# Convolution over four token phases with its LayerNorm inside the projection, query weights cast ahead, nine experts cast in layer 0

### What does this kernel compute?

```python
def conformer_conv(h, w_in, b_in, w_dw, b_dw, ln_g, ln_b, w_out, b_out):
    d = h.shape[-1]
    u = h @ w_in + b_in                                               # (B, L, 2D)
    y = u[..., :d] * jax.nn.sigmoid(u[..., d:])                       # GLU
    y = lax.conv_general_dilated(
        y, w_dw[:, None, :], window_strides=(1,), padding=[(CONV_WIDTH - 1, 0)],
        dimension_numbers=("NWC", "WIO", "NWC"), feature_group_count=d) + b_dw
    y = layer_norm(y, ln_g, ln_b)
    y = jax.nn.silu(y)
    return y @ w_out + b_out
...
    for layer in range(DEPTH):
        if layer < N_A:
            mix = conformer_conv(h, ...)
        else:
            q = rope_partial((h @ w_q[bi] + b_q[bi]).reshape(B, L, N_HEADS, HEAD_DIM), pos)
            att = swa_with_sinks(q, k_sh, v_sh, sinks[bi])
            mix = att.reshape(B, L, N_HEADS * HEAD_DIM) @ w_o[bi] + b_o[bi]
        h = layer_norm(ALPHA * h + mix, ln_mix_g[layer], ln_mix_b[layer])
        ffn = hier_moe(h, ...)
        h = layer_norm(ALPHA * h + ffn, ln_ffn_g[layer], ln_ffn_b[layer])
        if layer == N_A - 1:
            k_sh = rope_partial((h @ w_k + b_k).reshape(B, L, N_KV_HEADS, HEAD_DIM), pos)
            v_sh = (h @ w_v + b_v).reshape(B, L, N_KV_HEADS, HEAD_DIM)
    return h[:, N_META:]
```

### Which lines change?

The input of the convolution is written with its tokens split into four phases (token modulo 4). Transfers from SyncE's queue ("fold", 16 per block) bring four phases of 32 channels onto the 128 partitions, so one matmul serves four taps for four output phases: nine matmuls of 300 columns for 32 channels, 36 per block. Another 32 transfers per block ("unfold") bring the result back. The sums of LayerNorm are taken per block by matmuls, and the normalisation of a token tile is done inside the output projection, a tile ahead.

The key, value and query weights are cast to a bf16 copy in device memory during that projection, one cast of 1 MB per tile, and loaded as the last five expert tiles free their slots. Layer 0 casts nine experts ahead instead of eleven. The first expert's weights are loaded at the second last tile of the projection instead of the third. In layer 1, one cast in two of the attention stage moves to the output projection. The last combination has three buffers instead of two, and its first rows and LayerNorm vectors are loaded in freed expert slots.

```diff
-CVT = ([5 + (27 * i + 13) // 11 for i in range(11)], [5 + (27 * i + 13) // 8 for i in range(8)])
+CVT = ([5 + (27 * i + 13) // 9 for i in range(9)], [5 + (27 * i + 13) // 8 for i in range(8)])
...
+                if q == 2:
+                    prep(i + 1)
...
-            if i == 2:
+            if i == (len(tiles) - 2 if layer == 0 else 2):
+                X.add_slot(XS)
                 X.load(1)
+            each(i)
...
+    def convert_q(i):
+
+        src = wkv_d[:, i * 4096:(i + 1) * 4096] if i < 2 else wq_d[:, (i - 2) * 4096:(i - 1) * 4096]
+        S.copy(POOL, wbq[:, i * 4096:(i + 1) * 4096], src, f'cv{i % 2}', accw=[B_wbq[i // 2]])
...
+            if i >= N - NSLOT:
+                freed(i % NSLOT)
...
+    def fold(j):
+
+        (y, By), (t, Bt) = yb[j % 2], yp[j % 2]
+        first = True
+        for g in range(4):
+            for r in range(NS):
+                S.copy(SP, t[32 * r:32 * r + 32, g, :], y[32 * g:32 * g + 32, r, :], f'yp{j % 2}', reads=[By],
+                       writes=[Bt] if first else [], accw=[] if first else [Bt], cont=not first)
+                first = False
...
+    def unfold(j):
+
+        t, Bt = zp[j % 2]
+        first = True
+        for g in range(4):
+            for r in range(NS):
+                src = t[32 * r:32 * r + 32, g, :]
+                S.copy(SP, zcO[32 * g:32 * g + 32, j, r, :], src[:, TE // NS:NU], f'zp{j % 2}', reads=[Bt], accw=[B_zcO, B_zcE], cont=not first)
+                S.copy(SP, zcE[32 * g:32 * g + 32, j, r, :], src[:, 0:TE // NS], f'zp{j % 2}', reads=[Bt], accw=[B_zcO, B_zcE], cont=True)
+                first = False
...
+    def taps(j):
+        S.op(DVE, lambda e: e.tensor_tensor(out=diag[:], in0=cbv('i4').unsqueeze(1).broadcast_to([128, NS * NM * NS, 32]),
+                                            in1=wdp[:, j, :].unsqueeze(2).broadcast_to([128, NS * NM * NS, 32]), op=ALU.mult),
+             reads=[B_cb, B_wdp], writes=[Bdiag])
...
+    def conv(j, g):
+        t, Bt = yp[j % 2]
+        z, Bz = zp[j % 2]
         PC, Bpc = pC.get()
+        S.group(PE, [lambda e, m=m: e.matmul(PC[:, 0:NU], lhsT=diag[:, (g * NM + m) * NS:(g * NM + m + 1) * NS, :].rearrange("p s c -> p (s c)"),
+                                             rhs=t[:, g, m:m + NU], start=(m == 0), stop=(m == NM - 1)) for m in range(NM)],
+                reads=[Bdiag, Bt], writes=[Bpc])
+        S.op(ACT, lambda e: e.activation(out=z[:, g, :], in_=PC[:, 0:NU], func=AF.Identity, bias=cfv('bdwp', j * 4 + g)),
+             reads=[Bpc, B_cf], writes=[Bz] if g == 0 else [], accw=[] if g == 0 else [Bz])
...
+    def sums(j):
+
+        z, Bz = zp[j % 2]
+        S.op(DVE, lambda e: e.tensor_tensor(out=sq[:], in0=z[:], in1=z[:], op=ALU.mult), reads=[Bz], writes=[B_sq])
+        for P, Bp, t, Bt in ((P1, B1, z, Bz), (P2, B2, sq, B_sq)):
+            S.group(PE, [lambda e, g=g: e.matmul(P[:, 0:NU], lhsT=cbv('bones'), rhs=t[:, g, :], start=(j == 0 and g == 0), stop=(j == NJ - 1 and g == 3),
+                                                 skip_group_check=True) for g in range(4)],
+                    reads=[B_cb, Bt], writes=[Bp] if j == 0 else [], accw=[] if j == 0 else [Bp])
...
+        y, By = yb[j % 2]
+        for i, tg in enumerate(GROUPS):
...
+                u0, u1 = UP + c0 // NS, UP + c1 // NS
+                S.op(DVE, lambda e: e.scalar_tensor_tensor(out=y[:, :, u0:u1].rearrange("p s u -> p u s"), in0=PA[:, 0:n].rearrange("p (u s) -> p u s", s=NS),
+                                                           scalar=cfv('b1', j), in1=sg[:, 0:n].rearrange("p (u s) -> p u s", s=NS), op0=ALU.add, op1=ALU.mult),
+                     reads=[Bpa, Bsg, B_cf], writes=[By] if tg == G0 else [], accw=[] if tg == G0 else [By])
+                if tg == G0:
+                    S.op(DVE, lambda e: e.tensor_tensor(out=y[:, :, UP + 4:UP + 44], in0=y[:, :, UP + 4:UP + 44],
+                                                        in1=cfv('padmask').rearrange("p (u s) -> p s u", s=NS), op=ALU.mult),
+                         reads=[B_cf], writes=[By])
+            if i == 0:
+                if j == 0:
+                    taps(0)
+                if j > 1:
+                    sums(j - 2)
+            elif j > 0:
+                conv(j - 1, 2 * i - 2)
+                conv(j - 1, 2 * i - 1)
+        if j < NJ:
+            fold(j)
+        if j > 0:
+            unfold(j - 1)
+            if j < NJ:
+                taps(j)
+    sums(NJ - 1)
...
-    p12 = prot([6, 7, 0, 1])
-    for tg in GROUPS:
-        c0, c1 = tg
-        n = c1 - c0
-        P1, B1 = p12.get()
-        P2, B2 = p12.get()
-        S.group(PE, [lambda e, j=j: e.matmul(P1[:, 0:n], lhsT=ones, rhs=z[:, j, c0:c1], start=(j == 0), stop=(j == NJ - 1)) for j in range(NJ)],
-                reads=[B_cb] + [Bz[(j, tg)] for j in range(NJ)], writes=[B1])
-        for j in range(NJ):
-            vq, Bvq = bscr.get()
...
-        for j in range(NJ):
-            t1, Bt1 = fscr.get()
-            S.op(DVE, lambda e: e.tensor_tensor(out=t1[:, 0:n], in0=z[:, j, c0:c1], in1=st_mean[:, 0:n], op=ALU.subtract), reads=[Bz[(j, tg)], B_mean], writes=[Bt1])
-            t2, Bt2 = fscr.get()
-            S.op(DVE, lambda e: e.scalar_tensor_tensor(out=t2[:, 0:n], in0=t1[:, 0:n], scalar=cfv('clng', j), in1=st_rstd[:, 0:n], op0=ALU.mult, op1=ALU.mult),
-                 reads=[Bt1, B_rstd, B_cf], writes=[Bt2])
-            S.op(ACT, lambda e: e.activation(out=hbcol(j, c0, c1), in_=t2[:, 0:n], func=AF.Silu, bias=cfv('clnb', j)),
-                 reads=[Bt2, B_cf], writes=[HB[tg]] if j == 0 else [], accw=[] if j == 0 else [HB[tg]])
...
+    def norm(i):
...
+        for q in range(4):
+            t, Bt = ntmp.get()
+            tv = t[:, :, 0:n].rearrange("p j (s u) -> p j s u", s=NS)
+            st = [P[:, 256 + k * 128:256 + k * 128 + n].rearrange("p (s u) -> p s u", s=NS).unsqueeze(1).broadcast_to([128, 4, NS, m]) for k in range(2)]
+            S.op(DVE, lambda e: e.tensor_tensor(out=tv, in0=zc[:, 4 * q:4 * q + 4, :, uz:uz + m], in1=st[0], op=ALU.subtract), reads=[Bzc, Bp], writes=[Bt])
+            S.op(DVE, lambda e: e.tensor_tensor(out=tv, in0=tv, in1=st[1], op=ALU.mult), reads=[Bp], writes=[Bt])
+            for k in range(4):
+                j = 4 * q + k
+                S.op(ACT, lambda e: e.activation(out=hbcol(j, c0, c0 + n).rearrange("p (u s) -> p s u", s=NS), in_=tv[:, k], func=AF.Silu,
+                                                 bias=cfv('clnb', j), scale=cfv('clng', j)),
+                     reads=[Bt, B_cf], writes=[BH[i]] if j == 0 else [], accw=[] if j == 0 else [BH[i]])
+
+    norm(0)
+    norm(1)
...
+    lgall, Blg = mixer_out(0, TILES0, lambda kc, c0, n: hbcol(kc, c0, c0 + n), lambda c0, i: BH[i], wout, B_wout, bsp, B_bsp,
+                           lambda i: xe_d[TILES0[i][0]:TILES0[i][0] + TILES0[i][1], :], [], 0, X, convert_q, lambda i: norm(i) if i > 1 else None)
...
-    wkv, B_wkv = M.put("wkv", [128, NJ, 512], P0, BF16)
-    S.copy(POOL, wkv[:].rearrange("p k m -> p (k m)"), wkv_d[:, :], 'wkv', writes=[B_wkv])
...
+    def freed0(s):
+
+        if s == 0:
+            wkvt.append(M.put("wkv", [128, NJ, 512], P0 + 98304, BF16))
+            S.copy(SP, wkvt[0][0][:].rearrange("p k m -> p (k m)"), wbq[:, 0:8192], 'wkv', reads=[B_wbq[0]], writes=[wkvt[0][1]])
+        for q in {0: (), 1: (0,), 2: (1, 2), 3: (3,), 4: ()}[s]:
+            wqr.append(M.put(f"wqr{q}", [128, 4, D], P0 + 16384 * q, BF16))
+            S.copy(SP, wqr[q][0][:].rearrange("p k m -> p (k m)"), wbq[:, 8192 * (q + 1):8192 * (q + 2)], f'wq{q}', reads=[B_wbq[q + 1]], writes=[wqr[q][1]])
+        if s >= 3:
+            chi.append(M.put(f"cq_h{s - 3}", [128, D], qo + (s - 3) * 8192))
+            qload_h(s - 3)
...
-            convert(1, 1, [Em[(p - 1) % 2][1]])
+            if p % 2 == 1:
+                convert(1, 1, [Em[(p - 1) % 2][1]])
...
+    def load_h(i):
+        if i < len(TILES1):
+            hs[i] = fhb[i % 3]
+            S.copy(SP, hs[i][0][:, :], hres[2][0][i * 128:(i + 1) * 128, :], f'fh{i % 3}', reads=[hres[2][1]], writes=[hs[i][1]])
...
+    def freed1(s):
+
+        if s == 2:
+            gf.append(load_gb('ffn1', P0 + SLOTB))
+        if s == 3:
+            for k in range(3):
+                fhb.append(M.put(f"fh{k}", [128, D], P0 + 2 * SLOTB + k * 8192))
+            load_h(0)
+            load_h(1)
...
+    load_y(0)
+    load_y(1)
+    for i in range(len(TILES1)):
+        load_h(i + 2)
+        load_y(i + 2)
```

More of the change, by code:

```diff
@@ L383, in ln_rows, with mixer_out @@
              reads=[Brs, b[1]], writes=[Br])
-    def mixer_out(layer, tiles, lhs, lhsB, w, Bw, bsp, Bbsp, resid, resid_B, out_i, X):
-        rts = Rot([M.put(f"rt{layer}_{i}", [128, D], XS2 + 20480 + i * 8192) for i in range(3)])
-        hbt = Rot([M.put(f"hbt{layer}_{i}", [128, D], XS2 + 45056 + i * 4096, BF16) for i in range(2)])
+    def mixer_out(layer, tiles, lhs, lhsB, w, Bw, bsp, Bbsp, resid, resid_B, out_i, X, each, prep):
```

(112 more changed lines are left out.)

169 lines of the change are left out of this document (63 added, 106 removed).

### What did one profiled run look like?

The page is one execution under the profiler, slowest core; times in us unless marked ns, Lnnn a source line. Parts: engine busy times, 40 slices in busy tenths (PEclk is TensorE's granted clock), DMA queues, the critical chain, the costliest instruction groups (busy, mean ns, idle before and its releaser), DMA issues.

```text
span 3066.0 us, 41390 instructions; the slowest of 8 cores (2976.8 to 3066.0 us)
## 1 busy us (share of the span) xinstructions
PE 1991.0 (65%) x16141; PEld 1236.2 (40%) x16141; DVE 999.2 (33%) x1437; ACT 658.6 (21%) x971; POOL 460.0 (15%) x567
## 2 busy tenths in 40 slices
PE   5989999849971534577760688666981444667720
PEld 3545555314541423455550333333541333555520
DVE  1112112265443101122223564552443111222258
ACT  1100011252220211122220333651220111222210
POOL 1000000000003212243420000000003212334300
PEclk9989999979985867798885799557995876888865
DMA  6699677906356999777879586999546999878876
GB/s 104 100 144 125 87 109 101 111 0 167 125 129 111 227 225 198 195 184 205 189 184 223 178 206 124 135 113 181 175 124 123 222 204 209 202 181 186 190 254 259
DMA packets 100403, 498.93 MB, mean 163 GB/s; under 512 B 41497, under 2 KB 42137, under 8 KB 50306
## 3 DMA queue, kind: packets, MB, share of 16 engines
q0 software_dynamic: 76672, 310.86, 59.1%
q1 hardware_dynamic: 23538, 185.42, 17.3%
HBM read 900.89 MB, written 205.51 MB: 361 GB/s over the span
## 4 chain that ended last, share of the span: by engine, by line
PE 52%; another core or an unknown queue 14%; DMA 13%; DVE 7%; issue 7%; ACT 5%; POOL 1%; DVEq 0%; SPq 0%; ACTq 0%; POOLq 0%
PE ps L758 9%; PE ps L906 8%; PE ps L452 7%; PE ps L768 6%; PE ps L1105 5%; DMA wex<-w 5%; PE ps L928 4%; PE ps L931 4%; DMA cq_yb<-ysc 2%; PE ps L424 2%; DMA tbl<-g_rec,g_row 2%; DMA c_yb<-ysc 1%; DMA xs<-xe 1%; DVE hid L763 1%
## 5 line engine op out<-in xcount | busy, mean ns | idle before, releaser
L758 PE MATMUL ps<-xT,wex 128*128 128x128 bf16 x6208 | 416.5, 235 | 283.4 <-DMA wex<-w 257.7
L758 PEld LDWEIGHTS ps<-xT,wex 128*128 128x128 bf16 x6208 | 408.0, 107 | 320.3 <-issue 310.1
L768 PE MATMUL ps<-wex,hid 128*128 128x512 bf16 x776 | 224.9, 442 | 172.5 <-DVE hid L763 160.6
L776 DVE TENSOR_SCALAR y<-ps,g_tabs 128x512 f32<-128x512 f32 x194 | 139.1, 748 | 467.8 <-ACT y L774 368.7
L906 PE MATMUL ps<-yb,diag 128*128 128x512 bf16 (+1 forms) x1488 | 262.1, 333 | 2.5 <-DVE yb L944 2.5
L774 ACT ACTIVATE y<-ps,g_tabs 128x512 f32<-128x512 f32 x194 | 133.5, 688 | 439.5 <-DMA ysc<-y,g_idst 351.2
L738 PE MATMUL ps<-cb_sb,xg 128*128 128x128 bf16 x1552 | 110.3, 222 | 134.6 <-DMA xg<-hrow,g_itok 129.0
L768 PEld LDWEIGHTS ps<-wex,hid 128*128 128x128 bf16 x776 | 77.1, 107 | 280.2 <-issue 229.2
L763 DVE TENSOR_TENSOR hid<-ps,sa 128x256 bf16<-128x256 f32 x97 | 41.2, 425 | 448.3 <-ACT sa L761 405.9
L906 PEld LDWEIGHTS ps<-yb,diag 128*128 128x128 bf16 x1488 | 134.4, 97 | 124.3 <-issue 5.6
L170 POOL DMA_INDIRECT ysc<-y,g_idst x97 | 98.6, 1017 | 512.6 <-DVE y L776 472.5
(11 more groups left out here) (206 smaller groups left out, 2509.7 us busy)
## 6 DMA issues: line engine op xcount, KB each, us to landing
wex<-w POOLq DMA_DIRECT2D x135, 1024.0 KB
wbf<-w POOLq DMA_DIRECT2D x57, 1024.0 KB, 19.2
wex<-wbf SPq DMA_DIRECT2D x19, 3072.0 KB
hres<-rt SPq DMA_DIRECT2D x17, 1024.0 KB, 3.9
wsl<-win POOLq DMA_DIRECT2D x16, 1024.0 KB, 8.7
rt<-xe SPq DMA_DIRECT2D x9, 1024.0 KB, 5.0
cq_h<-hres SPq DMA_DIRECT2D x9, 1024.0 KB, 13.6
cq_ya<-ysc SPq DMA_DIRECT2D x9, 1024.0 KB, 7.8
```

Source lines behind the costliest of these rows:

```text
L758: S.group(PE, [lambda e, kc=kc: e.matmul(PH[:, c:c + 128], lhsT=w13[:, kc, c:c + 128], rhs=xt[:, kc, :], start=(kc == 0), stop=(kc == NJ - ...
L768: S.group(PE, [lambda e, f=f: e.matmul(P[:, :], lhsT=hd[:, f, :], rhs=w2[:, f, q * 512:(q + 1) * 512], start=(f == 0), stop=(f == 1)) for ...
L776: S.op(DVE, lambda e: e.tensor_scalar(out=dst, in0=P[:, :], scalar1=gate, scalar2=None, op0=ALU.mult), **kw)
```

### What were the times without the change?

| what | value |
|---|---|
| time, median of 3 runs | 3059.95 us (3053.81 to 3120.62) |
| the profiled execution: its time, and its span | 3067.15 us, 3066.0 us |
| TensorE matmul busy | 1991.0 us (65%) |
| VectorE, ScalarE, GpSimd busy | 999.2, 658.6, 460.0 us |
| output projection, 720 to 760 us: TensorE, VectorE, ScalarE busy; DMA share | 39.03, 19.37, 9.16 of 40 us; 0.45 |
| first experts, 1000 to 1200 us: TensorE busy; DMA share | 91.65 of 200 us; 1.01 |
| first attention blocks, 1940 to 1980 us: TensorE busy; DMA share | 25.53 of 40 us; 1.00 |
| last combination, 2940 to 3066 us: TensorE busy | 0 of 126 us |

### What was predicted before the run?

The prediction took TensorE to set the pace in the convolution stage. It summed 100 + 65 + 50 + 25 + 20 - 10 - 25 = 225 us saved, hence about 2835 us, range 2730 to 2940.

### What happened to the run time?

Run time went up by 4.5%.

The kernel became slower: 3214.2 us in the median of 10 runs (3193.61 to 3327.67), against 3072.35 us before (10 runs, 3053.81 to 3210.88). The ratio is 1.0453, with a 95% interval of 1.0414 to 1.0491. Some executions of either kernel are some per cent longer, with a lower granted clock on some of the cores: the medians and ranges of this paragraph contain them, while every ratio and all that follows leave them out. The profiled execution has a span of 3204.7 us on core 0, against 3066.0 us on core 0 before.

What follows compares the result with a forecast made beforehand.

Steps and rivals of the forecast that it cites:

- TensorE sets the pace, so matmuls saved are time saved: Convolution: TensorE busy all 100 us from 300 to 400 us; fewer matmuls save up to 170 us, 100 us counted.
- 5.8 us a block: Convolution: 36 matmuls of 300 columns and 8 for the sums take about 5.8 us per channel block, against 16.4 before.
- The forecast saw transfers as a load on the DMA engines: Convolution: transfers already fill 0.72 of the DMA engines; six casts leave, about 8 us each, 48 short transfers per block come.
- The strongest way to a slower kernel: Convolution: 768 small transfers from one queue take over 0.75 us each, a block 36 us or more, about 3130 us; slower 0.03.
- Of about 110 us of LayerNorm 65 go: Between convolution and projection: separate LayerNorm disappears, its tail and the first two tiles' normalisation remain; some 65 of 110 us saved.
- The normalisation beside the projection costs 10 us: Output projection: normalisation moves beside it, where VectorE is busy about half the time; 10 us taken back.
- 50 - 25 = 25 us: Experts: weights cast ahead save 50 us between 1600 and 1700 us; fewer expert casts and later first loads cost 25 us.
- 25 were forecast: Layer 1: spreading its casts into its projection removes most of the hole from 2100 to 2140 us, 25 us saved.
- instead of 20: Last combine, 126 us without TensorE: gains 20 us.

### Why was the prediction wrong?

**The cause, outright.** The kernel lost about 140 us because the first expert started 190.5 us later, of which later parts won 52 back. 126.0 of the 190.5 us arose up to the start of layer 0's output projection: the 48 small transfers by which each channel block is folded and unfolded stand on TensorE's path, by the time it takes to issue them one after another and to wait for the last. With the convolution one block later and 16 of the 48 transfers issued from GpSimd's queue, the same bytes and the same matmuls let the projection start at 653.4 us instead of 788.3, and the kernel took 1.0015 of the time before (0.9975 to 1.0055), against 1.0453 as written. Another 54.3 us arose in the projection, by an order of work that is told below. Putting the old convolution and LayerNorm back, with all else kept, gave 0.9886.

**TensorE sets the pace, so matmuls saved are time saved (100 us of the forecast's 225): this step failed.** The convolution's matmuls did shrink, if by less than forecast: 5.8 us a block were forecast with the sums, 136.9 / 16 = 8.6 us measured, part of it at the lower clock, and 6.9 us with the two edits named above. But TensorE waited 169.4 us in front of them, and a block took 31 to 40 us, 35.7 on average over the last nine, instead of 32.1. The forecast saw transfers as a load on the DMA engines, with 0.72 of them busy. They were less busy after the change (0.59 from 300 to 400 us). What counted was order. The product of a block is complete only after TensorE has passed the convolution of the block before; its fold then takes about 10 us to issue and, in most blocks of the chain, 8 to 17 us more until the last has landed, and only then TensorE goes on. That is a closed ring of about 37 us: in the block looked at, one product ended at 434.1 us and the next at 471.1, and SyncE's queue was idle for 3.0 us before the fold. Behind it lies a second limit of almost the same height, 48 issues of 0.62 us, 30 us on one queue. With the convolution one block later alone a block still took 35.3 us, and that queue was 70% of the chain; with 16 transfers moved to ScalarE's queue alone 38.1 us; with both, but on ScalarE's queue, 36.0, because ScalarE's own work then stood behind the issues; with both on GpSimd's queue 30.6 us. GpSimd's queue alone was not run.

**Even then the saved matmuls did not come out as time.** With both edits the last matmul of the convolution started at 581.9 us, against 590.7 before the change: 9 us of the 100. TensorE now waited 128.8 us for the squares of the convolution's result, which VectorE makes behind the building of the taps (5.16 us a block) and the product (below). The forecast put VectorE's part in the convolution at nothing. With these and the two other edits at once (in the projection the transposes issued ahead of the normalisation, and the bulk transfers held back) the kernel took 0.9796 of the time before, no clear gain on the one with the old convolution.

**The bursts.** Two of the waits for the fold, 50.0 and 44.6 us, more than half of the 169.4, fell where weight casts filled the DMA engines (share 1.02). The casts of the query weights were meant to go one to a tile of the projection, and the forecast counted nothing against them where they ran; nothing tied a cast to its tile, and eight of ten ran in the last blocks of the convolution. With these casts tied to their tiles and the projection's weights loaded in four parts the kernel took 3164.6 and 3165.1 us, about 3.6% above the kernel before instead of 4.5%: the two waits went, and others grew to 24 to 30 us.

**The strongest way to a slower kernel, transfers of 0.75 us each from one queue, 36 us a block, 3130 us**, named the right place and the right length of a block, and got a chance of 3%. The length is partly luck: the transfers took 0.62 us, less than its threshold, and by that sum alone the queue would have been just fast enough at 30 us. What it left out is that the issue of the fold lies in line with its landing and with TensorE's work, and so adds to them.

**Of about 110 us of LayerNorm 65 go: mis-sized.** From the last matmul of the convolution to the first of the projection 71.6 us passed before (590.7 to 662.3, where the first, 16-token tile began) and 52.4 after (735.9 to 788.3): 19 us won. To the first full tile it is 102.0 us before and 69.5 after. The forecast took all of TensorE's 36 us from 600 to 680 us for LayerNorm's sums; about 15 of them are that first tile of the projection. After the change the sums end at about 739 us, but 80 transfers had still to be issued, 50 us of SyncE's queue, and the statistics started behind the last of them, at 769.3 us.

**The normalisation beside the projection costs 10 us: mis-sized.** From its first to its last matmul the projection took 227.0 us before, with the end of the old LayerNorm still in it, and 281.3 after, 54 us more. VectorE and ScalarE had time, as forecast (busy for 144 and 125 of 282 us); the order in ScalarE's queue did not fit, and TensorE waited 49.1 us in nine tiles for copies that stood behind the next tile's Silu operations. With the transposes ahead of the normalisation the projection took 229.9 us, and the kernel 1.0262 of the time before.

**The rest was near.** Between the first expert and the first query block 50 - 25 = 25 us were forecast, and 25.1 came (737.6 to 712.5 us). That the sum fits so well is luck: the experts grew by 16.6 us instead of 25, and the way from them to the first query block shrank by 41.7 us instead of 50. From the first query block to layer 1's last projection matmul 25 were forecast, 21 came; the end gained 9 us instead of 20.

### What carries over to other kernels?

A layout that saves matmuls by moving data between partitions has to be costed as a path: issue of each transfer, one after the other, plus the landing of the last, in line with whatever must come before and after; a DMA share well under 1 says nothing about it. Look for the ring: which instruction, in the order of its engine, stands ahead of the one that feeds it, and give such a loop one more step of lead. Then ask what waits next: here one more step of lead alone won under 1%, with 16 transfers moved to GpSimd's queue as well 4.4% of the time before, and even so VectorE's squares kept TensorE from its gain. And where a queue has no dependence on the work it is written beside, it runs ahead of it, so bulk transfers land where they were not meant to.

### What did the runs show of the hardware?

**Issue time.** A transfer of 32 rows held SyncE's queue for 0.51 to 0.69 us (median 0.59, from 400 to 500 us), with 616, 512 or 88 bytes a row alike; ScalarE's for a median of 0.61 and GpSimd's for 0.50. The weight loads of the experts, 128 rows and 3 MB, held SyncE's for 0.32 us. The issue time grew where the DMA engines were full: at a share of 1.03, in the kernel with all four edits, 11 transfers took 30.20 us. The Trainium skill, "DMA: Bandwidth & Descriptors", section "Issuing engines are not separate DMA queues", says that issuing from several engines saves only the sequencer's time, "usually small relative to the DMA itself". For one transfer of the fold these runs agree, 0.59 us of issue against a median of 12.9 us to its landing (300 to 500 us); but 48 of them, one after the other, were 30 us of a 36 us block, and there the sequencer's time was what counted.

**Waiting costs twice.** From 300 to 400 us the granted clock was 1.00 before the change, while TensorE was busy without a break; after it, 0.83 in the same stretch, a mix of the two levels, 2.4 and 1.2 GHz. A group of 18 of the convolution's matmuls took 4.66 us right after a wait of 4.97 us for the fold, and the next group, behind 12 us of work without a wait, 2.47 us (455.40 and 467.48 us, changed kernel). That TensorE runs at one of these two levels by how busy it has been is in the Trainium skill, "TensorE: Matmul & The Clock Gate", Part 1; the rows agree.

**A strided write.** Writing the product phase by phase, neighbouring bf16 elements 616 bytes apart, took VectorE 2486 ns for 512 columns, against 750 ns in order, by the rows of the two traces for this tile (before, then after):

```profile
L944 DVE SCALAR_TENSOR_TENSOR yb<-ps,cf_sb,fs x19: 395/750/752, 304.6 to 497.3; 128x512 bf16<-128x512 f32 x12, 128x176 bf16<-128x176 f32 x7
L960 DVE SCALAR_TENSOR_TENSOR yb<-ps,cf_sb,fs x16: 978/2486/2532, 299.7 to 488.6; 128x512 bf16<-128x512 f32 x11, 128x176 bf16<-128x176 f32 x5
```

It lies in the ring, 1.7 us a block. The Trainium skill, "SBUF — State Buffer", section "Door 1: The DMA port swizzle", says that accesses which move to a new 16-byte line each time pay a penalty; the rows agree, without showing that this is the reason.
